# A token mix step with keys and queries made ahead of the statistics, and the second norm's rows transposed by DMA

## What was changed

Four things are done at once.

- VectorE makes keys and queries ahead of the statistics, and of the statistics keeps the two reductions; the small operations on 128x4 and 128x8 go to GpSimd, in front of its power.
- TensorE's order in the step: the transposes of the next tile's first norm go ahead of `Pvb`, those of the keys ahead of the gates.
- ScalarE normalises the heads' outputs in two halves, the first between the two gates, with `ktx` and `gbx` ahead of it.
- The rows of the second norm are no longer transposed by TensorE: SyncE starts a DMA transpose from `xn2` right into the destination, and VectorE scales that in place.

```diff
+            def turn_h2(k):
+                e.wait_ge(a_xn2, k + 1)
+                if k == 0:
+                    e.wait_ge(t_sc, 2)
+                elif 4 < k < 16:
+                    e.wait_ge(o_h2, 16 * (k - 4))
+                elif k == 16:
+                    e.wait_ge(d_q32, 1)
+                e.dma_start_transpose(out=h2T[:, k] if k < 4 else h2st[:] if k < 16 else h2S[:], in_=xn2[:]).then_inc(m_h2, 16)
...
                     if k1 >= 0:
-                        e.wait_ge(a_xn2, k1 + 1)
+                        turn_h2(k1)
                         e.wait_ge(o_x1[xslot(k1)], 16 * n_x1[xslot(k1)])
...
             def mvp(k):
                 m = mv[k % 2]
+                te = tab[:, 16:24] if k == 16 else tab[:, 8:16]
+                e.wait_ge(l_tab, 16)
+                e.wait_ge(d_sm, k + 1)
+                j = own.mark(e.tensor_scalar(out=m[:, 4:8], in0=m[:, 0:4], scalar1=-1.0 / 128, scalar2=None, op0=ALU.mult))
+                e.wait_ge(own_p, j)
+                j = own.mark(e.tensor_tensor(out=m[:, 44:48], in0=m[:, 4:8], in1=m[:, 4:8], op=ALU.mult))
+                e.wait_ge(own_p, j)
...
+                e.tensor_tensor(out=m[:, 20:24], in0=te[:, 4:8], in1=m[:, 44:48], op=ALU.subtract)
                 e.wait_ge(d_mv, k + 1)
+                j = own.mark(e.tensor_scalar(out=m[:, 24:32], in0=m[:, 8:16], scalar1=1.0 / 128, scalar2=None, op0=ALU.mult))
+                e.wait_ge(own_p, j)
+                j = own.mark(e.tensor_tensor(out=m[:, 24:32], in0=m[:, 24:32], in1=m[:, 16:24], op=ALU.add))
+                e.wait_ge(own_p, j)
                 e.tensor_tensor(out=m[:, 32:40], in0=m[:, 24:32], in1=mhalf.broadcast_to([128, 8]), op=ALU.pow).then_inc(p_mv, 1)
...
-            def T2(k):
...
-                for j in range(8):
-                    ins = e.transpose(out=eighthb(S1, j), in_=xn2[:, j * 128:(j + 1) * 128], identity=identb)
-                ins.then_inc(t_xn2, 1)
...
                 Pva(i)
-                Pvb(i)
                 if i + 1 < NT:
                     T1(i + 1)
-                if k1 >= 0:
-                    T2(k1)
+                Pvb(i)
+                PkT(i)
+                Pgb(i)
                 Pga(i)
-                Pgb(i)
-                PkT(i)
                 Pqk(i)
...
                 vax(i)
                 vbx(i)
+                ktx(i)
+                gbx(i)
+                onx(k, 0)
                 gax(i)
-                gbx(i)
-                ktx(i)
                 qkx(i)
-                onx(k)
+                onx(k, 1)
...
             def h2x(k):
-                e.wait_ge(t_xn2, k + 1)
...
+                e.wait_ge(m_h2, 16 * (k + 1))
+                h2 = h2T[:, k] if k < 4 else h2st[:] if k < 16 else h2S[:]
+                e.tensor_tensor(out=h2, in0=h2, in1=wn2b, op=ALU.mult).then_inc(d_h2, 1)
...
+                if i > 2:
+                    kTx(i)
+                    qTx(i)
                 stats(k)
                 if i + 1 < NT:
                     hTx(i + 1)
-                if i > 2:
-                    kTx(i)
                 if k1 >= 0:
                     h2x(k1)
-                if i > 2:
-                    qTx(i)
```

More of the change, by code:

```diff
@@ L356, in build_program @@
         t_o, t_u, d_S, p_S, p_Sb = sem("t_o"), sem("t_u"), sem("d_S"), sem("p_S"), sem("p_Sb")
+        d_sm = sem("d_sm")
         a_osq, d_mv, p_mv, p_nm, a_on, d_og = (sem("a_osq"), sem("d_mv"), sem("p_mv"), sem("p_nm"), sem("a_on"),
@@ L359, in build_program @@
         t_og, a_ogT, t_y, d_x1 = sem("t_og"), sem("a_ogT"), sem("t_y"), sem("d_x1")
-        a_sq2, p_rs2, a_xn2, t_xn2, d_h2 = sem("a_sq2"), sem("p_rs2"), sem("a_xn2"), sem("t_xn2"), sem("d_h2")
+        a_sq2, p_rs2, a_xn2, d_h2 = sem("a_sq2"), sem("p_rs2"), sem("a_xn2"), sem("d_h2")
+        m_h2 = sem("m_h2")
         a_sinb, d_qz, d_vb, t_so, a_so, t_us, d_us, p_sn, a_sn = (
@@ L447, in sync @@
                     load_rope(i + 2)
+                if i == 16:
+                    turn_h2(k1)
                 if k1 >= 0:
@@ L453, in sync @@
                 store_sin(u)
+            turn_h2(14)
             store_h2(14)
@@ L458, in sync @@
             store_x1(15)
+            turn_h2(15)
             store_h2(15)
             store_x1(16)
+            turn_h2(16)
             e.wait_ge(o_s, 16 * 8)
@@ L593, in mvp @@
                 m = mv[k % 2]
+                te = tab[:, 16:24] if k == 16 else tab[:, 8:16]
[5 more added lines that the diff above has]
+                e.wait_ge(own_p, j)
+                if k < 2 or k == 16:
+                    e.tensor_copy(out=m[:, 16:20], in_=te[:, 0:4])
+                e.tensor_tensor(out=m[:, 20:24], in0=te[:, 4:8], in1=m[:, 44:48], op=ALU.subtract)
                 e.wait_ge(d_mv, k + 1)
+                j = own.mark(e.tensor_scalar(out=m[:, 24:32], in0=m[:, 8:16], scalar1=1.0 / 128, scalar2=None, op0=ALU.mult))
+                e.wait_ge(own_p, j)
+                j = own.mark(e.tensor_tensor(out=m[:, 24:32], in0=m[:, 24:32], in1=m[:, 16:24], op=ALU.add))
+                e.wait_ge(own_p, j)
                 e.tensor_tensor(out=m[:, 32:40], in0=m[:, 24:32], in1=mhalf.broadcast_to([128, 8]), op=ALU.pow).then_inc(p_mv, 1)
@@ L668, in tail @@
                 elif c == 13:
-                    e.wait_ge(t_xn2, 17)
+                    e.wait_ge(m_h2, 16 * 17)
                     e.wait_ge(o_h2, 16 * 12)
@@ L902, in Psc @@
                     e.wait_ge(d_hT, i + 2)
-                if i >= 3:
-                    e.wait_ge(d_h2, i - 2)
                 for h in range(8):
@@ L1075, in tail @@
                     Po(15)
-                elif c == 4:
-                    T2(14)
                 elif c == 5:
@@ L1085, in tail @@
                 elif c == 9:
-                    T2(15)
                     Py(16, 0)
                     Py(16, 1)
-                elif c == 12:
-                    T2(16)
             def Pdn(s, ti, hf, nd, c):
@@ L1232, in gbx @@
                 e.wait_ge(t_gb, i + 1)
+                if i >= 3:
+                    e.wait_ge(d_og, i - 2)
                 e.activation(out=sg[gset(i)][:, 4:8, :].rearrange("p h d -> p (h d)"), in_=bank(gbbank(i)), func=AF.Silu).then_inc(a_gb, 1)
@@ L1265, in osq, with onx @@
                 e.activation(out=sq[:], in_=src, func=AF.Square).then_inc(a_osq, 1)
-            def onx(k):
+            def onx(k, g):
                 m = mv[k % 2]
[L1269 to L1274, removed]
+                if g == 0:
+                    e.wait_ge(p_nm, k + 1)
+                    if k >= 1:
+                        e.wait_ge(t_og, k)
+                    else:
+                        e.wait_ge(d_kT, 3)
+                for h in range(4 * g, 4 * g + 4):
                     src = quarter(O0 + h // 4, h % 4) if k < 16 else oS[:, h, :]
@@ L1280, in onx @@
                                            bias=m[:, 36 + h:37 + h])
-                ins.then_inc(a_on, 1)
+                if g == 1:
+                    ins.then_inc(a_on, 1)
             def ogTx(k):
@@ L1293, in sq2 @@
                 if k >= 1:
-                    e.wait_ge(t_xn2, k)
+                    e.wait_ge(m_h2, 16 * k)
                 e.activation(out=xn2[:], in_=X[xslot(k)][:], func=AF.Square, accum_out=st[:, 4:5]).then_inc(a_sq2, 1)
@@ L1384, in tail @@
                 elif c == 3:
-                    onx(15)
+                    onx(15, 0)
+                    onx(15, 1)
                     xn2x(14)
@@ L1389, in tail @@
                     ogTx(15)
-                    onx(16)
+                    onx(16, 0)
+                    onx(16, 1)
                 elif c == 6:
@@ L1601, in stats @@
                 m = mv[k % 2]
-                te = tab[:, 16:24] if k == 16 else tab[:, 8:16]
                 o2 = heads(bank(O1)) if k < 16 else oS[:, 4:8]
                 e.wait_ge(a_osq, k + 1)
[L1605 to L1618, removed]
+                if k >= 2:
+                    e.wait_ge(p_nm, k - 1)
+                e.tensor_reduce(out=m[:, 0:4], in_=o2, axis=AX.X, op=ALU.add).then_inc(d_sm, 1)
+                e.tensor_reduce(out=m[:, 8:16], in_=sq[:], axis=AX.X, op=ALU.add).then_inc(d_mv, 1)
             def ogx(k):
```

## The computation

```python
h = rmsnorm(x, w_norm1)
qa, fa, ia, ga, qb, kb, vb, gb = split(h @ w_in)      # 8 x 512 columns
f = lb + (1 - lb) * sigmoid(fa)                       # keys of the first group: 1 - f
oa, s_a = hgrn2_chunked(qa, 1 - f, log(f), ia, s_a)   # S_t = diag(f_t) S_{t-1} + k_t v_t^T
oa = rmsnorm(oa, norm_a) * silu(ga)                   # per head
ob, s_b = retention_chunked(rope(qb), rope(kb), vb, s_b, log_gamma)
ob = groupnorm(ob, norm_b) * silu(gb)                 # per head: mean and variance
x = x + concat(oa, ob) @ w_out
h = rmsnorm(x, w_norm2)
c = conv_b + causal_conv3(h @ w_ffn_in, conv_w)
u, g = split(c)
x = x + (silu(g) * u) @ w_ffn_out
y = rmsnorm(x, w_norm_f)
```

## Baseline

| | us |
|---|---|
| Time, median of 3 runs | 1047.95 (1045.96 to 1090.08) |
| The profiled execution: time / span of its slowest core | 1040.8 / 1039.3 |
| TensorE matmul busy | 908.8 (87%) |
| VectorE busy | 672.1 (65%) |
| ScalarE busy | 548.2 (53%) |
| GpSimd busy | 340.8 (33%) |
| Granted TensorE clock, all cores | 0.957 to 0.966 |

### One profiled run, no edit

The page is one execution under the profiler, slowest core; times in us unless marked ns, Lnnn a source line. Parts: engine busy times, 40 slices in busy tenths (PEclk is TensorE's granted clock), DMA queues, the critical chain, the costliest instruction groups (busy, mean ns, idle before and its releaser), DMA issues.

```text
span 1039.3 us, 20126 instructions; the slowest of 8 cores (1034.2 to 1039.3 us)
## 1 busy us (share of the span) xinstructions
PE 908.8 (87%) x6000; PEld 492.3 (47%) x6000; DVE 672.1 (65%) x1060; ACT 548.2 (53%) x1222; POOL 340.8 (33%) x554
## 2 busy tenths in 40 slices
PE   1978888888888888898879699997999979999897
PEld 1644555555555555554334244443444434444343
DVE  1665777777677777767569227885268861688722
ACT  3436666666776777765666114654146540456501
POOL 4113343333333333343233104443034440244400
PEclk9987999999999999999899899998999989999999
DMA  9993243222222233259859822001130011200012
GB/s 171 173 197 119 85 100 112 86 90 99 90 87 95 96 96 97 86 101 191 160 102 194 169 81 82 9 9 42 42 124 9 6 48 40 102 30 6 6 41 101
DMA packets 33273, 92.89 MB, mean 89 GB/s; under 512 B 3600, under 2 KB 10000, under 8 KB 33168
## 3 DMA queue, kind: packets, MB, share of 16 engines
q1 hardware_dynamic: 25776, 63.81, 18.1%
q0 software_dynamic: 7392, 27.79, 16.9%
HBM read 88.72 MB, written 30.65 MB: 115 GB/s over the span
## 4 chain that ended last, share of the span: by engine, by line
PE 29%; DVE 24%; ACT 16%; issue 14%; DMA 11%; POOL 4%; ACTq 1%; DVEq 1%; POOLq 0%; SPq 0%
PE ps L1105 16%; DVE cc L1784 5%; DVE cc L1787 4%; DMA Wfo<-w_fo 4%; ACT cc L1440 4%; DMA RA_win<-w_in 3%; PE ps L800 3%; PE ps L1130 2%; PE ps L968 2%; PE ps L781 2%; DMA Sin<-ss 2%; DVE mv L1615 2%; DMA X<-x 2%; ACT sq L1265 1%; DVE mv L1611 1%
## 5 line engine op out<-in xcount | busy, mean ns | idle before, releaser
L1130 PE MATMUL ps<-h2T,RA_wfi 128*128 128x512 bf16 x1280 | 288.9, 381 | 9.7 <-DVE cc L1787 9.6
L1130 PEld LDWEIGHTS ps<-h2T,RA_wfi 128*128 128x128 bf16 x1280 | 122.2, 98 | 156.8 <-issue 20.2
L800 PE MATMUL ps<-RA_win,hT 128*128 128x512 bf16 x816 | 189.6, 384 | 0.0
L1105 PE MATMUL ps<-Wfo,actT 128*128 128x512 bf16 x704 | 161.1, 393 | 24.6 <-DVE ccS L1800 15.7
L1784 DVE SCALAR_TENSOR_TENSOR cc<-ps,convw,cc 128x511 f32<-128x511 f32 x176 | 131.1, 745 | 27.4 <-ACT carry L1445 24.9
L1787 DVE SCALAR_TENSOR_TENSOR cc<-ps,convw,cc 128x510 f32<-128x510 f32 x176 | 131.7, 748 | 18.3
L1440 ACT ACTIVATE cc<-ps,convw 128x512 f32<-128x512 f32 x176 | 133.3, 780 | 17.9 <-PE ps L1130 17.3
L749 POOL TENSOR_TENSOR actT<-cc,sgl 128x512 bf16<-128x512 f32 x88 | 103.0, 1170 | 80.2 <-DVE cc L1787 69.7
L1105 PEld LDWEIGHTS ps<-Wfo,actT 128*128 128x128 bf16 x704 | 70.9, 101 | 113.8 <-issue 36.5
L1411 ACT ACTIVATE sgl<-cc 128x512 bf16<-128x512 f32 x88 | 55.4, 630 | 127.2 <-POOL cc L730 103.9
L800 PEld LDWEIGHTS ps<-RA_win,hT 128*128 128x128 bf16 x816 | 78.2, 99 | 84.3 <-issue 4.5
(11 more groups left out here) (173 smaller groups left out, 1399.5 us busy)
## 6 DMA issues: line engine op xcount, KB each, us to landing
X<-x SPq DMA_DIRECT2D x18, 512.0 KB, 3.8
x1s<-X SPq DMA_DIRECT2D x17, 512.0 KB, 2.7
X<-x1s SPq DMA_DIRECT2D x17, 512.0 KB, 3.2
y<-X SPq DMA_DIRECT2D x17, 512.0 KB, 2.6
RA_win<-w_in POOLq DMA_DIRECT2D x8, 1024.0 KB, 33.7
Sin<-ss SPq DMA_DIRECT2D x16, 512.0 KB, 3.7
nss<-Sin SPq DMA_DIRECT2D x16, 512.0 KB, 3.7
RA_wfi<-w_fi POOLq DMA_DIRECT2D x8, 1024.0 KB, 24.8
```

The lines of the kernel that those rows point to most:

```text
L800: ins = e.matmul(bank(bk), lhsT=hT[i % 3][:, k, :], rhs=Win[:, m, k, :], start=k == 0, stop=k == 7)
L1105: return e.matmul(bank(S0 + nd % 3), lhsT=lhs, rhs=Wfo[:, c, hf * 512:(hf + 1) * 512], start=c == 0, stop=c == 21)
L1130: ins = e.matmul(bank(f % 4), lhsT=w, rhs=h2T[:, :, k, :], start=k == 0, stop=k == 7)
```

## Timing with the edit

Run time went up by 2.4%.

| | before | after |
|---|---|---|
| Time, median (us) | 1047.45 | 1072.32 |
| Ratio to before, 95% interval | | 1.0241 [1.0218, 1.0264] |
| Span of the profiled execution's slowest core (us) | 1039.3 | 1071.2 |
| Mean length of a step, mask to mask, 13 steps (us) | (445.07 - 97.98)/13 = 26.70 | (450.37 - 101.69)/13 = 26.82 |
| First product with the samples' rows, in the second slice (us) | 628.81 | 660.68 |

Each median is of four runs, of which one on either side was in a slower state (1090.08 and 1141.06 us); the ratio is that of the other three.

The account below looks back on a forecast made before the run. The prediction took TensorE to set the pace, idling only for VectorE's queries: 2.4 us of wait and about 0.5 us of transposes saved in each of fourteen steps, 41 us, and a few at the end, gave 1006 us, range 988 to 1042.

Parts of the forecast that it names:

- 41 us for the steps: In the token mix's steps: some 2.9 us saved in each of fourteen steps, 41 us.
- TensorE's wait for the queries goes away: Before the keys' transposes TensorE waits for VectorE's queries, 29.4 us over twelve steps; this wait of 2.4 us should go.
- The first half of the normalisation on ScalarE should still be in time for the next scores: On ScalarE in each step: the normalisation's first half would not delay the next scores; no cost was counted.
- the 2.9 us of the forecast: Expected saving in each of fourteen steps: TensorE's 2.4 us wait and about 0.5 us of transposes.
- the sum: Per step on TensorE: 2.4 us of wait and about 0.5 us for eight transposes go, some 2.9 us.
- has room: GpSimd in each step: five more small operations in front of the power would fit; no cost was counted.
- In the steps the DMA transpose lands within the time that is free: Between normalised rows and next mask: about 9 us free for the transfer; a plain store of 256 KB lands in 2.2.
- A few at the end of the stage: At the token mix's end: a few us saved, as TensorE no longer waits for the last rows.
- strongest way to a slower kernel: In the steps: transfer takes 15 us, loop about 29.7 us a step, time about 1085 us; slower by over 2%: 0.14.
- the 10.5 us estimated from eight times that figure: DMA transpose in the steps: eight 128x128 blocks in a row at 1309 ns; the sum would lose about 1.5 us a step.

## Review

### Why the prediction was wrong

The forecast was 41 us for the steps and a few more at the end of the token mix, 1006 us in all. The kernel took 1072.32 us, 2.4% more than before. (Differences between kernels are taken here from their ratios to the kernel before, which ran beside each of them.) **The main cause is the place of one copy on ScalarE.** The scores need ScalarE's copy of the rotated queries and keys, and the change put that copy behind the first half of the normalisation, which waits for GpSimd; so the scores wait 3.0 us in every step, and the gain of the steps is gone. With the copy alone put in front of the normalisation, the changed kernel took 1033.8 us, 37 us less. **The second cause is the DMA transpose at the end of the token mix**, where two transfers land late: with the last three tiles' rows transposed by TensorE again, the kernel took 1052.4 us, 18 us less. With both, it took 1014.4 us, 3.0% less than before and inside the range forecast.

- **TensorE's wait for the queries goes away: right.** It was 29.4 us over twelve steps before, and is in no list after. But a step was as long as ever, 26.82 us mask to mask against 26.70, with a wait of 3.0 us in another place: the scores wait for ScalarE's copy of the rotated queries and keys, 39.2 us in 13 steps.
- **"The first half of the normalisation on ScalarE should still be in time for the next scores": this step failed.** In the changed order the copy stands behind that half, which waits for GpSimd's power and the small product behind it, at 3.0 us a step. With the copy alone put ahead of the normalisation, a step took 24.02 us: 2.8 us shorter, nearly the 2.9 us of the forecast. The mechanism of the sum was right; ScalarE's order gave it back.
- **GpSimd "has room": wrong in kind.** It is busy 35% of the span, but its work lies in a row on the way to the next scores: the norm's statistics, the states' decay and copy, the two rotary sums, then five small operations and the power. An engine with much idle time can still be the loop. In that row each small delay counts once per step.
- **In the steps the DMA transpose lands within the time that is free: right.** It took 3.1 us where some 9 were free. Fourteen transposes of the same size that nobody read left the kernel at 0.9884 of before, against 0.9869 without them.
- **What the DMA transpose changes on VectorE was missing from the sum: 21 us, as long as the copy stands behind the normalisation.** With TensorE transposing all rows again, and everything else of the change kept, the kernel took 1031.6 us, 39 us less than the changed one; 18 of these are the end of the token mix, 21 the steps. The rows that a DMA has transposed lie in SBUF, so the product that scales them reads two tiles from SBUF instead of one from PSUM and one from SBUF. It takes 1.21 us either way. But GpSimd's square of the mean, a 128x4 operation that runs beside it, takes 1.18 us instead of 0.20, right in the row that the scores wait for. With the product moved to where GpSimd is idle, and only that, the square took 0.20 us again and the ratio fell from 1.0067 to 0.9964, 11 of the 21 us. The remaining 10 us were not isolated; in the trace the moved product holds up the residual, and TensorE waits 7.7 us for the states in 7 steps.
- **These 21 us and the 37 us of the copy are not to be added.** With the copy in front, and the DMA transposes still in the steps, the square still takes 1.17 us in the median, but TensorE no longer waits for the copy, and a step takes 24.02 us, less than the 25.27 us with all rows on TensorE and the copy behind. Whether TensorE's transposes would gain anything more with the copy in front was not run.
- **TensorE's clock went with the wait.** After one wait of 3.0 us the granted clock of the next 4 us was 0.64, a mean of its full 2.4 GHz and the lower 1.2 GHz, and seven products there took 3.08 us, where the next eight took 1.89. From 100 to 440 us the clock was 0.94 in the changed kernel, 0.97 with all rows on TensorE, and 0.99 with the copy first. It does not account for the remaining 10 us: with the scaling product moved it was 0.97 as well.
- **"A few at the end of the stage": the wrong way, by 27 us.** The prediction named a transfer of 15 us as its strongest way to a slower kernel, but for the steps, and did not ask it of the stage where the weights of the feed-forward part load. There two of the three transposes took 16.9 and 25.3 us, with the DMA engines full, and VectorE, in order, stood 10.6 and 21.6 us before the product of these rows, with the convolutions behind it. With these three on TensorE again the kernel was 18 us faster; not the full wait, because TensorE then waits 10.2 us for the feed-forward output weights. Why these two took so long is open. The load on the DMA engines alone does not settle it: two plain transfers that SyncE started right behind the second of them (512 KB for the last norm's weights, 44 KB of convolution weights) landed after 25.6 and 21.1 us, but after 16.2 and 10.2 us in the kernel with the last rows on TensorE, where the DMA engines were as full (share 1.01 to 1.03). Whether the transposes' small packets are the reason was not tried.
- **The copy's place and the late transposes are independent.** Put right one at a time they lower the ratio by 0.0350 and 0.0174, together by 0.0541.

The Trainium skill, "SBUF — State Buffer", section "Who interferes with whom", says that VectorE and GpSimd share one pair of SBUF ports, and that a VectorE instruction with two SBUF inputs keeps out a GpSimd instruction that reads SBUF, whichever comes second waiting for the other's end. The trace agrees: GpSimd's square takes 1.18 us beside the product of two SBUF tiles, 0.20 beside the one that reads PSUM. It agrees the other way round too: VectorE's keys, a product of two SBUF tiles, took 0.68 us in their old place and 1.71 us in the new one, where GpSimd is at the states' decay. One pair does not fit: in their old place the keys started 1.0 us into GpSimd's power, which took 1.65 us, and did not wait for its end (timeline of the kernel before):

```profile
170.02 1.65 POOL L595 TENSOR_TENSOR mv<-mv,cst 128x8 f32<-128x8 f32 x1 [1.83 <-DVE mv L1617]
...
171.02 0.68 DVE L1553 TENSOR_TENSOR qkT<-th,ff 128x512 bf16<-128x512 f32 x1
```

The 1309 ns that the Trainium skill, "VectorE: DVE Perf Modes", section "The three transpose paths", gives for a 128x128 DMA transpose does not add up here: the transposes of eight such blocks landed 3.1 us after their issue, not after the 10.5 us estimated from eight times that figure.

### What to carry to other kernels

When a wait on the slowest engine is taken away, write down the next loop with its orders on all engines, also those that are mostly idle; here it went from the residual through GpSimd and ScalarE back to the scores, and putting one copy ahead of an operation that waits was worth 37 us. Moving a transpose from TensorE to the DMA also moves the next operation's input from PSUM to SBUF: look at what GpSimd does beside that operation, and at where its result is waited for. Ask the landing time of a new transfer for every stage in which it runs, above all for one in which weights load, and keep an in-order engine from standing before it.

### What the runs showed that was not expected

A GpSimd operation on 128x4 took 1.18 us or 0.20 us, by where VectorE's product beside it had its input. And a DMA transpose of 256 KB from SBUF to SBUF was cheap while the DMA engines had room, 3.1 us from issue to landing, with 1.2 to 2.4 us on SyncE's queue for the issue; while weights filled the engines, two of them took 16.9 and 25.3 us.
